# Weight tiles laid out by the host in the order in which the kernel loads them

## The chip, the cores and the metric

The kernel runs on the eight cores of one Trainium2 chip, one program on all of them with different data, and nothing passes between the cores. Each core has five engines: PE (TensorE, the matrix multiply), ACT (ScalarE), DVE (VectorE), POOL (GpSimd) and SP (SyncE), and 16 DMA engines that move data between the memory outside the core and its SBUF. The metric is the device time of the slowest core, in microseconds (us); less is better.

## The reference

Two layers of a diffusion backbone. Each layer is a half-step SwiGLU feed-forward block (FFN), a token mixer, and another FFN; the mixer is a recurrent block (RG-LRU) in layer 0 and grouped-query attention in layer 1. Each of these six steps first normalises and modulates its input.

```python
def sub_in(x, g, m, sidx):
    shift, scale = m[:, sidx, 0], m[:, sidx, 1]
    return rmsnorm(x, g[sidx]) * (1 + scale[:, None, :]) + shift[:, None, :]

def swiglu(h, w_gu, w_down):
    gt, up = jnp.split(h @ w_gu, 2, axis=-1)
    return (jax.nn.silu(gt) * up) @ w_down

m = jax.nn.silu(cvec) @ mod_w[layer] + mod_b[layer]           # modulation, 9 x 1024 numbers a layer
x = x + 0.5 * gate * swiglu(sub_in(x, g, m, 0), ffn_w_gu[layer, 0], ffn_w_down[layer, 0])
x = x + gate * mixer(sub_in(x, g, m, 1))                      # RG-LRU, or attention
x = x + 0.5 * gate * swiglu(sub_in(x, g, m, 2), ffn_w_gu[layer, 1], ffn_w_down[layer, 1])
```

The width is 1024 and the hidden width of the FFN 2816. All inputs and weights are float32. Attention also returns its keys and values, and the recurrent block its last states.

## The kernel before

Each core works on 1024 tokens. The activations `xT` stay in SBUF for the whole program, transposed (features on partitions), in float32. The stages follow one another in the same order on each engine: load and transpose x (eight tiles `xtok` of 128 tokens, two buffers), FFN 0, the recurrent block, FFN 1, FFN 2, attention, FFN 3, and the output.

No weight stays in SBUF. They come through a ring of six **slots** (`s_slot`), each 128 partitions by 4096 bfloat16 elements, 8 KB in a partition, 1 MB in all. A planner (`plan`, in `build_program`) fixes the order of the loads ahead of time: `mod` (a 512-column piece of the modulation weights, 36 loads), `gu` (256 gate and 256 up columns, 44), `dn` (128 columns of the down projection, 32), `win` (8, the recurrent block's input), `wlo`, `wq` and `wo` (7 in all, the recurrent output, the attention input and output). Its second argument is the number of DMAs that fill the slot; each adds 16 to the slot's semaphore, and PE waits for the sum. POOL issues the loads in that order (`pool_program`, L1227 to L1260), each as soon as PE has used what stood in the slot before, so it runs as far ahead as six slots allow. The DMA also casts float32 to bfloat16: 2 MB are read for 1 MB written.

The weights lie in memory as the reference has them, as matrices with rows of 512 to 9216 columns. A slot holds in each partition eight pieces of eight rows (22 for `dn`). So one load of `mod` is 128 x 8 runs of 512 elements (2 KB read, 1 KB written each), one of `gu` is two DMAs of 128 x 8 runs of 256 elements, one of `dn` 128 x 22 runs of 128 elements. The two lines that show this:

```python
POOL.dma_start(out=sv[:, :, g, :], in_=wv[:, :, c0:c0 + 256]).then_inc(s_in, 16)                    # gu, g = 0, 1
POOL.dma_start(out=sl[:, 0:FC * 128].rearrange("p (fc c) -> p fc c", fc=FC), in_=wd[...])           # dn
```

SP issues all other transfers on its own queue, in float32 without a cast: the tiles of x at the start (L1280, runs of 4 KB), the constants of attention (L1285 to L1290) once FFN 2 is done, and for each of eight token tiles the stores of keys and values (`nk`, `nv`, L1293 and L1294, runs of 1 KB) out of two staging buffers `s_kvst`. ACT fills a staging buffer at L846 and waits, from the third tile on, until the stores of two tiles earlier have landed. DVE waits at L1084 for the five constants before it scales the first queries. Queue q1 in the profile is SP's, q0 is POOL's. PE's matmuls stand in L429 (gate and up), L449 (down), L383 and L589 (modulation), L401 (sum of squares), L680 (transposes of x and y), L570 (transposes of queries and keys), L626 to L648 (attention).

Of the kernel before, what the change touches and what calls it, by code (L numbers as in the profile page):

```python
# [12 lines left out]
D = 1024  # L13
DC = 8
# [5 lines left out]
DFF = 2816  # L20
FC = 22
NCH = FC // 2
# [8 lines left out]
SLOT_ELEMS = 4096  # L31
# [37 lines left out]
def build_program():  # L69
    nc = bass.Bass("TRN2", target_bir_lowering=False)  # L70
    PE, ACT, DVE, POOL, SP = nc.tensor, nc.scalar, nc.vector, nc.gpsimd, nc.sync

    def din(name, shape, dt=F32):
        return nc.dram_tensor(name, list(shape), dt, kind="ExternalInput").ap()
# [19 lines left out]
    lru_w_in = din("lru_w_in", [1, D, 2 * D])  # L94
# [5 lines left out]
    lru_w_out = din("lru_w_out", [1, D, D])  # L100
    att_w_qkv = din("att_w_qkv", [1, D, 1536])
    att_q_g = din("att_q_g", [1, HD])
    att_k_g = din("att_k_g", [1, HD])
    att_w_o = din("att_w_o", [1, D, D])
    final_g = din("final_g", [D])
    y_out = dout("y", [T, D])
    st_out = dout("st", [8, D])
# [4 lines left out]
    with stack:  # L112
# [224 lines left out]
        plan(("win", 0), 2)  # L337
        plan(("win", 1), 2)
        for dc in range(DC):
            if 0 < dc < DC - 1:  # L340
                plan(("win", dc + 1), 2)
# [25 lines left out]
        def mod_src(l, ch):  # L367
            return mod_w[l].rearrange("(dc p) f -> p dc f", p=128)[:, :, ch * 512:(ch + 1) * 512]


        def pe_mod(idx):
# [846 lines left out]
        def pool_program():  # L1218
            POOL.wait_ge(gw_zero, 1)
            for hb in range(2):  # L1220
                src = lru_gate_w[0].rearrange("a b (dc h) k j -> h k (a b) dc j", h=2)[hb]
                POOL.dma_start(out=gw[hb * 64:(hb + 1) * 64, :, :, hb * 64:(hb + 1) * 64], in_=src).then_inc(gw_in, 16)
            in_slot = [None] * NSLOT
            for key in loads:
                i, _ = slot_want[key]
                sl, s_in = slots[i], slot_in[i]
                if key == ("wq", 0):  # L1227

                    pass
                if in_slot[i] is not None:  # L1230
                    POOL.wait_ge(*slot_done[in_slot[i]])
                in_slot[i] = key
                kind = key[0]
                if kind == "mod":
                    POOL.dma_start(out=sl[:].rearrange("p (dc f) -> p dc f", dc=DC),  # L1235
                                   in_=mod_src(key[1], key[2])).then_inc(s_in, 16)
                elif kind == "gu":
                    wv = w_gu[key[1] // 2, key[1] % 2].rearrange("(dc p) f -> p dc f", p=128)
                    sv = sl[:].rearrange("p (dc g c) -> p dc g c", dc=DC, g=2)
                    for g in range(2):  # L1240
                        c0 = g * DFF + key[2] * 256
                        POOL.dma_start(out=sv[:, :, g, :], in_=wv[:, :, c0:c0 + 256]).then_inc(s_in, 16)  # L1242
                elif kind == "dn":
                    wd = w_down[key[1] // 2, key[1] % 2].rearrange("(fc p) d -> p fc d", p=128)
                    POOL.dma_start(out=sl[:, 0:FC * 128].rearrange("p (fc c) -> p fc c", fc=FC),  # L1245
                                   in_=wd[:, :, key[2] * 128:(key[2] + 1) * 128]).then_inc(s_in, 16)
                elif kind == "win":
                    win = lru_w_in[0].rearrange("(dc p) f -> p dc f", p=128)
                    sv = sl[:, 0:2048].rearrange("p (dc g c) -> p dc g c", dc=DC, g=2)
                    for g in range(2):  # L1250
                        c0 = g * D + key[1] * 128
                        POOL.dma_start(out=sv[:, :, g, :], in_=win[:, :, c0:c0 + 128]).then_inc(s_in, 16)
                elif kind == "wq":
                    wq = att_w_qkv[0].rearrange("(dc p) f -> p dc f", p=128)
                    POOL.dma_start(out=sl[:].rearrange("p (dc f) -> p dc f", dc=DC),
                                   in_=wq[:, :, key[1] * 512:(key[1] + 1) * 512]).then_inc(s_in, 16)
                else:
                    wo = (lru_w_out if kind == "wlo" else att_w_o)[0].rearrange("(dc p) f -> p dc f", p=128)
                    POOL.dma_start(out=sl[:].rearrange("p (dc f) -> p dc f", dc=DC),
                                   in_=wo[:, :, key[1] * 512:(key[1] + 1) * 512]).then_inc(s_in, 16)  # L1260
# [44 lines left out]
        act_program()  # L1305
        dve_program()
        pool_program()
        sp_program()
    return nc
# [84 lines left out]
```

## Time and profile before

| | us |
|---|---|
| median of 2 runs | 1606.21 |
| lowest and highest | 1597.84, 1614.59 |
| the profiled execution's own time | 1611.57 |
| span of its slowest core (core 0) | 1610.4 |
| spans of the others | 1590.8 to 1609.9 |

How to read it: the page of the profile describes the slowest core. Shares of busy time are means over stages with different limits, so the stages are read one by one. A packet in the DMA rows is one contiguous run that one of the 16 DMA engines moved, and its bytes are those written; for a load with a cast, twice as many are read. A wait is put down to what came last before it ended.

### The profile page before, as it was taken

To read this page: it belongs to the slowest core of one execution; us is meant where nothing else is said; L and a number is where in the kernel's file an instruction comes from. 1 tells how busy PE (TensorE), PEld (TensorE's weight loads), DVE (VectorE), ACT (ScalarE), POOL (GpSimd) and SP (SyncE) were. 2 spreads that over 40 slices of the span, in tenths; PEclk is the share of its full clock that TensorE was granted. 3 is DMA by queue.
4 is the path that set the end of the run, shared out by engine and by line. 5 is a ranking of instruction groups with operands and counts; after the bars stand their busy time and mean duration, and the time that the engine had idled before them with its cause. 6 is when DMAs were issued, how large, how long until landed. Compare 5 with 4: busy or idle time off the path is not lost.

```text
span 1610.4 us, 20605 instructions; the slowest of 8 cores (1590.8 to 1610.4 us)
## 1 busy us (share of the span) xinstructions
PE 1365.4 (85%) x7126; PEld 656.6 (41%) x7254; DVE 566.6 (35%) x835; ACT 624.1 (39%) x1063; POOL 174.8 (11%) x186
## 2 busy tenths in 40 slices
PE   2599999766644799999799999968799987999994
PEld 2244444323321344444344444335455533444442
DVE  3321111159996422111231211169444533211114
ACT  1621110389983611110331110188688925111006
POOL 2112011011110021111101011102000000110100
PEclk7699999987766899999999999977688998999997
DMA  9999956669992589769936658487900023665502
GB/s 166 166 150 147 99 55 62 92 82 139 140 125 27 79 108 141 68 55 91 102 41 75 59 51 86 58 133 105 152 1 1 1 34 46 78 63 54 55 0 105
DMA packets 256652, 132.57 MB, mean 82 GB/s; under 512 B 116584, under 2 KB 254496, under 8 KB 256552
## 3 DMA queue, kind: packets, MB, share of 16 engines
q0 software_dynamic: 248160, 119.29, 64.5%
q1 hardware_dynamic: 8392, 11.95, 2.3%
q8 instruction: 62, 1.02, 0.3%
q14 instruction: 38, 0.31, 0.1%
HBM read 244.18 MB, written 6.32 MB: 156 GB/s over the span
## 4 chain that ended last, share of the span: by engine, by line
PE 72%; DVE 13%; ACT 6%; issue 5%; DMA 3%; DVEq 0%; SPq 0%; ACTq 0%
PE ps L429 38%; PE ps L449 19%; PE ps L474 4%; PE ps L648 3%; PE ps L626 3%; PE ps L644 3%; DMA s_xtok<-xin 2%; ACT s_hT L737 2%; DVE s_xc L1017 2%; DVE s_xn L954 1%; DVE s_qkv L1084 1%; DVE s_iu L1034 1%; DVE s_iu L1043 1%; DVE s_iu L1040 1%; ACT s_sq L719 1%
## 5 line engine op out<-in xcount | busy, mean ns | idle before, releaser
L429 PE MATMUL ps<-s_hT,s_slot 128*128 128x512 bf16 x2754 | 614.6, 383 | 40.4 <-ACT s_hT L737 37.2
L429 PEld LDWEIGHTS ps<-s_hT,s_slot 128*128 128x128 bf16 x2816 | 276.4, 98 | 372.9 <-issue 48.9
L449 PE MATMUL ps<-s_act,s_slot 128*128 128x512 bf16 x1380 | 303.1, 379 | 5.5 <-DVE s_act L987 4.0
L757 ACT ACTIVATE s_sg<-ps 128x512 f32<-128x512 f32 x176 | 104.6, 597 | 484.8 <-PE ps L429 484.7
L987 DVE TENSOR_TENSOR s_act<-s_sg,ps 128x512 bf16<-128x512 f32 x176 | 120.9, 688 | 482.8 <-PE ps L429 471.3
L719 ACT ACTIVATE s_sq<-s_xT 128x512 bf16<-128x512 f32 x112 | 61.6, 618 | 378.0 <-PE ps L401 258.8
L449 PEld LDWEIGHTS ps<-s_act,s_slot 128*128 128x128 bf16 x1408 | 137.5, 98 | 171.1 <-issue 5.9
L964 DVE SCALAR_TENSOR_TENSOR s_xT<-ps,s_coefg,s_xT 128x512 f32<-128x512 f32 x96 | 67.6, 746 | 303.2 <-PE ps L449 256.8
L1242 POOL DMA_DIRECT2D s_slot<-ffn_w_gu x88 | 77.1, 887 | 579.7 <-PE ps L429 298.0
L885 ACT ACTIVATE s_PT<-ps,s_maskb 128x512 bf16<-128x512 f32 x192 | 129.1, 687 | 15.3 <-PE ps L626 3.3
L954 DVE TENSOR_TENSOR s_xn<-s_xT,s_rstd 128x512 f32<-128x512 f32 x112 | 76.4, 692 | 66.3 <-ACT s_rstd L728 48.6
L648 PE MATMUL ps<-s_PT,s_ones_b 128*128 128x512 bf16 x192 | 80.8, 421 | 5.2 <-ACT s_PT L885 4.2
L1149 DVE RECIPROCAL s_rec<-ps 128x512 f32<-128x512 f32 x16 | 53.7, 3358 | 83.3 <-PE ps L648 83.3
L1245 POOL DMA_DIRECT2D s_slot<-ffn_w_down x32 | 42.9, 1342 | 365.9 <-PE ps L429 296.2
L626 PE MATMUL ps<-s_qT,s_kT 128*128 128x256 bf16 x384 | 80.8, 297 | 0.0
L737 ACT ACTIVATE s_hT<-s_xn,s_coef 128x512 bf16<-128x512 f32 x96 | 73.1, 807 | 10.7 <-DVE s_xn L954 10.6
L644 PE MATMUL ps<-s_PT,s_Vt 128*128 128x512 bf16 x177 | 74.4, 420 | 0.1
L518 PE MATMUL ps<-s_xcb,s_gw 128*128 128x512 bf16 x63 | 25.8, 584 | 56.7 <-ACT s_xcb L783 56.7
L502 PE MATMUL ps<-s_hT,s_slot 128*128 128x512 bf16 x249 | 60.3, 403 | 12.6 <-ACT s_hT L737 11.7
L626 PEld LDWEIGHTS ps<-s_qT,s_kT 128*128 128x128 bf16 x384 | 40.6, 106 | 54.9 <-issue 40.1
L1235 POOL DMA_DIRECT2D s_slot<-mod_w x36 | 31.7, 888 | 242.3 <-PE ps L383 102.4
L556 PE MATMUL ps<-s_slot,s_hT 128*128 128x512 bf16 x186 | 48.3, 424 | 11.2 <-ACT s_hT L737 10.6
(142 smaller groups left out, 945.8 us busy)
## 6 DMA issues: line engine op xcount, KB each, us to landing
s_slot<-ffn_w_gu POOLq DMA_DIRECT2D x88, 512.0 KB, 11.7
s_slot<-mod_w POOLq DMA_DIRECT2D x36, 1024.0 KB, 14.8
s_slot<-ffn_w_down POOLq DMA_DIRECT2D x32, 704.0 KB, 10.1
s_xtok<-xin SPq DMA_DIRECT2D x8, 512.0 KB, 7.7
s_slot<-lru_w_in POOLq DMA_DIRECT2D x16, 256.0 KB, 7.7
y<-s_ytok SPq DMA_DIRECT2D x8, 512.0 KB, 2.6
s_slot<-att_w_qkv POOLq DMA_DIRECT2D x3, 1024.0 KB, 10.7
s_slot<-lru_w_out POOLq DMA_DIRECT2D x2, 1024.0 KB, 13.2
```

Source lines behind the costliest of these rows:

```text
L429: mm = PE.matmul(ps[b][:], sv[:, dc, g, jj * 128:(jj + 1) * 128], hT[:, dc, half(tt)], start=(dc == 0), stop=(dc == DC - 1))
L449: mm = PE.matmul(ps[bb[tt]][:], sv[:, fc, :], act[:, fc, half(tt)], start=(fc == 0), stop=(fc == FC - 1))
L626: mm = PE.matmul(ps[b][:, j * 256:(j + 1) * 256], kT[:, g, kc * 128:(kc + 1) * 128], qT[:, g * 4 + hp * 2 + j, sg_ * SEG:(sg_ + 1) * SEG], ...
L644: mo = PE.matmul(ps[bo][:], Vt[:, kc, g * HD:(g + 1) * HD], PT[i % 4][:], start=(kc == 0), stop=(kc == KC - 1))
L648: ms = PE.matmul(ps[bs][:], ones_b[:], PT[i % 4][:], start=(kc == 0), stop=(kc == KC - 1))
L719: ACT.activation(out=sq[i % 4][:], in_=xT[:, dc, half(tt)], func=AF.Square).then_inc(squared[s], 1)
L737: ACT.activation(out=hT[:, dc, half(tt)], in_=xn[i % 2][:], func=AF.Identity, bias=coef[:, 1, dc:dc + 1], scale=coef[:, 0, dc:dc + 1]).the ...
L757: ACT.activation(out=sg[k % 4][:], in_=p[:], func=AF.Silu).then_inc(silu_at[f], 1)
L885: ACT.activation(out=PT[i % 4][:], in_=p[:], func=AF.Exp, bias=mb[:, col:col + 1], scale=SCALE).then_inc(p_at, 1)
L954: DVE.tensor_tensor(out=xn[i % 2][:], in0=xT[:, dc, half(tt)], in1=rstd[:, half(tt)], op=ALU.mult).then_inc(xn_at[s], 1)
L987: DVE.tensor_tensor(out=act[:, ch * 2 + jj, half(tt)], in0=sg[k % 4][:], in1=p[:], op=ALU.mult).then_inc(prod_at[f], 1)
L1242: POOL.dma_start(out=sv[:, :, g, :], in_=wv[:, :, c0:c0 + 256]).then_inc(s_in, 16)
```

## The change

The host lays each weight out as the slots want it, one block of 128 partitions by up to 4096 elements for each load. In SBUF every slot holds the same bytes at the same places as before. Every load is now one DMA with one run in each partition: 16 KB read and 8 KB written for `mod`, `gu`, `wlo`, `wq` and `wo`, 11 KB and 5.5 KB for `dn`, 8 KB and 4 KB for `win`. Loads of `gu` and `win` are one DMA where they were two, so the planner counts 16 where it counted 32. Nothing else moves: the order of the loads, what POOL waits for ahead of each, and the programs of PE, ACT, DVE and SP are the same. The host's work is outside the measured time.

```diff
-    mod_w = din("mod_w", [2, D, 9 * D])
+    mod_w = din("mod_w", [2, 18, 128, SLOT_ELEMS])
-    w_gu = din("ffn_w_gu", [2, 2, D, 2 * DFF])
-    w_down = din("ffn_w_down", [2, 2, DFF, D])
+    w_gu = din("ffn_w_gu", [2, 2, NCH, 128, SLOT_ELEMS])
+    w_down = din("ffn_w_down", [2, 2, DC, 128, FC * 128])
...
-                plan(("gu", f, ch), 2)
+                plan(("gu", f, ch), 1)
...
                 if kind == "mod":
-                    POOL.dma_start(out=sl[:].rearrange("p (dc f) -> p dc f", dc=DC),
-                                   in_=mod_src(key[1], key[2])).then_inc(s_in, 16)
+                    POOL.dma_start(out=sl[:], in_=mod_w[key[1], key[2]]).then_inc(s_in, 16)
                 elif kind == "gu":
-                    wv = w_gu[key[1] // 2, key[1] % 2].rearrange("(dc p) f -> p dc f", p=128)
-                    sv = sl[:].rearrange("p (dc g c) -> p dc g c", dc=DC, g=2)
-                    for g in range(2):
-                        c0 = g * DFF + key[2] * 256
-                        POOL.dma_start(out=sv[:, :, g, :], in_=wv[:, :, c0:c0 + 256]).then_inc(s_in, 16)
+                    POOL.dma_start(out=sl[:], in_=w_gu[key[1] // 2, key[1] % 2, key[2]]).then_inc(s_in, 16)
                 elif kind == "dn":
-                    wd = w_down[key[1] // 2, key[1] % 2].rearrange("(fc p) d -> p fc d", p=128)
-                    POOL.dma_start(out=sl[:, 0:FC * 128].rearrange("p (fc c) -> p fc c", fc=FC),
-                                   in_=wd[:, :, key[2] * 128:(key[2] + 1) * 128]).then_inc(s_in, 16)
+                    POOL.dma_start(out=sl[:, 0:FC * 128], in_=w_down[key[1] // 2, key[1] % 2, key[2]]).then_inc(s_in, 16)
```

`win`, `wq`, `wlo` and `wo` are changed in the same way. On the host, each weight is reshaped and transposed once, for example:

```diff
+                  ffn_w_gu=lay(ffn_w_gu, (2, 2, 8, 128, 2, NCH, 256), (0, 1, 5, 3, 2, 4, 6),
+                               (2, 2, NCH, 128, SLOT_ELEMS)),
```

POOL's queue at the start of the program, before the change (the line, what is written and read, the shape of the destination with its runs, and how many such in a row):

```order
L1222 DMA s_gw<-lru_gate_w 64x32x64 x2
L1235 DMA s_slot<-mod_w 128x8x512 x5
L1242 DMA s_slot<-ffn_w_gu 128x8x256 x2
L1235 DMA s_slot<-mod_w 128x8x512
L1242 DMA s_slot<-ffn_w_gu 128x8x256 x2
```

and the same place after it:

```order
L1219 DMA s_gw<-lru_gate_w 64x32x64 x2
L1229 DMA s_slot<-mod_w 128x4096 x5
L1231 DMA s_slot<-ffn_w_gu 128x4096
L1229 DMA s_slot<-mod_w 128x4096
L1231 DMA s_slot<-ffn_w_gu 128x4096
```

Each slot is one DMA with one run a partition; the order is the same, and so is the load of `s_gw`.

POOL's queue around attention, before:

```order
L1255 DMA s_slot<-att_w_qkv 128x8x512 x3
L1264 DMA s_Vt<-cv 128x4x256
L1235 DMA s_slot<-mod_w 128x8x512 x6
L1259 DMA s_slot<-att_w_o 128x8x512 x2
L1242 DMA s_slot<-ffn_w_gu 128x8x256 x22
```

and after:

```order
L1237 DMA s_slot<-att_w_qkv 128x4096 x3
L1245 DMA s_Vt<-cv 128x4x256
L1229 DMA s_slot<-mod_w 128x4096 x6
L1241 DMA s_slot<-att_w_o 128x4096 x2
L1231 DMA s_slot<-ffn_w_gu 128x4096 x11
```

The 22 DMAs of the gate and up weights of the last FFN have become 11, and `s_Vt` stands where it stood.

## Rows read from the trace of the kernel before

**Rows 1.** The page of the profile: parts 1, 2 and 3, slowest core

```profile
PE 1365.4 (85%) x7126; PEld 656.6 (41%) x7254; DVE 566.6 (35%) x835; ACT 624.1 (39%) x1063; POOL 174.8 (11%) x186
...
DMA packets 256652, 132.57 MB, mean 82 GB/s; under 512 B 116584, under 2 KB 254496, under 8 KB 256552
...
q0 software_dynamic: 248160, 119.29, 64.5%
...
q8 instruction: 62, 1.02, 0.3%
```

**Rows 2.** The page, part 5: line, engine, tiles, count, busy us, mean ns, idle before, releaser

```profile
L429 PE MATMUL ps<-s_hT,s_slot 128*128 128x512 bf16 x2754 | 614.6, 383 | 40.4 <-ACT s_hT L737 37.2
...
L449 PE MATMUL ps<-s_act,s_slot 128*128 128x512 bf16 x1380 | 303.1, 379 | 5.5 <-DVE s_act L987 4.0
...
L1242 POOL DMA_DIRECT2D s_slot<-ffn_w_gu x88 | 77.1, 887 | 579.7 <-PE ps L429 298.0
```

**Rows 3.** Waits of the whole run: us in total, times, longest us

```profile
PE ps L680 <- DMA s_xtok<-xin: 27.2, 7, 12.6
```

**Rows 4.** The chain of waits, first 78 us: start us, us, what

```profile
5.89 3.86 DMA s_xtok<-xin
...
13.43 15.00 DMA s_xtok<-xin
...
30.59 8.05 DMA s_xtok<-xin
...
40.80 7.62 DMA s_xtok<-xin
...
74.10 3.90 PE ps L429 x9
```

**Rows 5.** The DMA view, 7.5 to 9 us

```profile
DMA packets 130, 0.48 MB, mean 322 GB/s; under 512 B 12, under 2 KB 12, under 8 KB 130
```

**Rows 6.** The DMA view, 28.5 to 31 us

```profile
DMA packets 389, 0.40 MB, mean 159 GB/s; under 512 B 2, under 2 KB 389, under 8 KB 389
```

**Rows 7.** The DMA view, queues, 32.5 to 34.5 us: packets, MB, share of 16 engines

```profile
q1 hardware_dynamic: 107, 0.42, 62.5%
q0 software_dynamic: 117, 0.12, 47.6%
```

**Rows 8.** The DMA view, issues of the first 30 us: count, size, median us to landing

```profile
s_slot<-mod_w POOLq DMA_DIRECT2D x5, 1024.0 KB, 38.7
...
s_slot<-ffn_w_gu POOLq DMA_DIRECT2D x2, 512.0 KB, 53.6
```

**Rows 9.** The DMA view, issues from 1040 to 1075 us

```profile
s_slot<-mod_w POOLq DMA_DIRECT2D x3, 1024.0 KB, 25.9
...
s_maskadd<-maskadd SPq DMA_DIRECT2D x1, 24.0 KB, 13.1
```

**Rows 10.** Timeline of DVE, 1064 to 1071 us: start us, us, what, idle before

```profile
1069.67 1.66 DVE L1084 SCALAR_TENSOR_TENSOR s_qkv<-s_qkv,s_ssq,s_qg 128x128 f32<-128x128 f32 x6 [0.17 <-DVE s_ssq L1079]
```

**Rows 11.** The DMA view, 1107 to 1110 us

```profile
nv<-s_kvst SPq DMA_DIRECT2D x1, 128.0 KB, 1.8
```

**Rows 12.** The DMA view, 1124 to 1126 us

```profile
nv<-s_kvst SPq DMA_DIRECT2D x1, 128.0 KB, 7.9
```

**Rows 13.** Timeline of the POOL queue, 960 to 1350 us

```profile
1116.00 0.87 POOL L1259 DMA_DIRECT2D s_slot<-att_w_o  x1 [19.51 <-PE ps L556]
...
1120.20 6.12 POOL L1242 DMA_DIRECT2D s_slot<-ffn_w_gu  x7 [1.23 <-PE ps L556]
```

**Rows 14.** Timeline of the SP queue, 0 to 1700 us

```profile
1124.62 0.64 SPq L1294 DMA_DIRECT2D nv<-s_kvst  x1
```

**Rows 15.** Timeline of ACT, 1110 to 1150 us

```profile
1132.58 0.63 ACT L846 ACTIVATE s_kvst<-s_qkv 128x512 f32<-128x512 f32 x1 [3.14 <-DMA nv<-s_kvst]
...
1135.85 0.60 ACT L852 ACTIVATE s_qT<-ps 128x512 bf16<-128x512 f32 x1 [2.33 <-PE ps L570]
...
1141.34 0.20 ACT L870 ACTIVATE s_nbias<-s_bm 128x1 f32<-128x1 f32 x1 [1.91 <-DVE s_bm L1136]
```

More of the change, by code:

```diff
@@ L99, in build_program @@
     lru_lambda = din("lru_lambda", [1, 2, D])
-    lru_w_out = din("lru_w_out", [1, D, D])
-    att_w_qkv = din("att_w_qkv", [1, D, 1536])
+    lru_w_out = din("lru_w_out", [2, 128, SLOT_ELEMS])
+    att_w_qkv = din("att_w_qkv", [3, 128, SLOT_ELEMS])
     att_q_g = din("att_q_g", [1, HD])
     att_k_g = din("att_k_g", [1, HD])
-    att_w_o = din("att_w_o", [1, D, D])
+    att_w_o = din("att_w_o", [2, 128, SLOT_ELEMS])
     final_g = din("final_g", [D])
@@ L336, in build_program @@
         plan_ffn(0)
-        plan(("win", 0), 2)
-        plan(("win", 1), 2)
+        plan(("win", 0), 1)
+        plan(("win", 1), 1)
         for dc in range(DC):
             if 0 < dc < DC - 1:
-                plan(("win", dc + 1), 2)
+                plan(("win", dc + 1), 1)
             for m in mods[MOD_AT_LRU[dc]:MOD_AT_LRU[dc + 1]]:
@@ L1247, in pool_program @@
                 elif kind == "win":
[L1248 to L1252, printed above, removed]
+                    POOL.dma_start(out=sl[:, 0:2048], in_=lru_w_in[key[1]]).then_inc(s_in, 16)
                 elif kind == "wq":
-                    wq = att_w_qkv[0].rearrange("(dc p) f -> p dc f", p=128)
@@ L1255, in pool_program @@
-                    POOL.dma_start(out=sl[:].rearrange("p (dc f) -> p dc f", dc=DC),
-                                   in_=wq[:, :, key[1] * 512:(key[1] + 1) * 512]).then_inc(s_in, 16)
-                else:
-                    wo = (lru_w_out if kind == "wlo" else att_w_o)[0].rearrange("(dc p) f -> p dc f", p=128)
-                    POOL.dma_start(out=sl[:].rearrange("p (dc f) -> p dc f", dc=DC),
-                                   in_=wo[:, :, key[1] * 512:(key[1] + 1) * 512]).then_inc(s_in, 16)
+                    POOL.dma_start(out=sl[:], in_=att_w_qkv[key[1]]).then_inc(s_in, 16)
+                elif kind == "wlo":
+                    POOL.dma_start(out=sl[:], in_=lru_w_out[key[1]]).then_inc(s_in, 16)
+                else:
+                    POOL.dma_start(out=sl[:], in_=att_w_o[key[1]]).then_inc(s_in, 16)
@@ L1334 @@
     nc = _NC_CACHE["nc"]
-    shared = dict(mod_w=f(mod_w), mod_b=f(mod_b), norm_g=f(norm_g), ffn_w_gu=f(ffn_w_gu), ffn_w_down=f(ffn_w_down),
-                  lru_w_in=f(lru_w_in), lru_conv_w=f(lru_conv_w), lru_conv_b=f(lru_conv_b), lru_gate_w=f(lru_gate_w),
-                  lru_gate_b=f(lru_gate_b), lru_lambda=f(lru_lambda), lru_w_out=f(lru_w_out), att_w_qkv=f(att_w_qkv),
-                  att_q_g=f(att_q_g), att_k_g=f(att_k_g), att_w_o=f(att_w_o), final_g=f(final_g),
+    lay = lambda a, shape, order, out: f(f(a).reshape(shape).transpose(order)).reshape(out)
+    shared = dict(mod_w=lay(mod_w, (2, 8, 128, 18, 512), (0, 3, 2, 1, 4), (2, 18, 128, SLOT_ELEMS)),
+                  mod_b=f(mod_b), norm_g=f(norm_g),
+                  ffn_w_gu=lay(ffn_w_gu, (2, 2, 8, 128, 2, NCH, 256), (0, 1, 5, 3, 2, 4, 6),
+                               (2, 2, NCH, 128, SLOT_ELEMS)),
+                  ffn_w_down=lay(ffn_w_down, (2, 2, FC, 128, 8, 128), (0, 1, 4, 3, 2, 5), (2, 2, DC, 128, FC * 128)),
+                  lru_w_in=lay(lru_w_in, (8, 128, 2, 8, 128), (3, 1, 0, 2, 4), (DC, 128, 2048)),
+                  lru_conv_w=f(lru_conv_w), lru_conv_b=f(lru_conv_b), lru_gate_w=f(lru_gate_w),
+                  lru_gate_b=f(lru_gate_b), lru_lambda=f(lru_lambda),
+                  lru_w_out=lay(lru_w_out, (8, 128, 2, 512), (2, 1, 0, 3), (2, 128, SLOT_ELEMS)),
+                  att_w_qkv=lay(att_w_qkv, (8, 128, 3, 512), (2, 1, 0, 3), (3, 128, SLOT_ELEMS)),
+                  att_q_g=f(att_q_g), att_k_g=f(att_k_g),
+                  att_w_o=lay(att_w_o, (8, 128, 2, 512), (2, 1, 0, 3), (2, 128, SLOT_ELEMS)), final_g=f(final_g),
                   ident=np.eye(128, dtype=np.float32))
```

6 lines of the change are left out of this document (1 added, 5 removed).

## The prediction

> **What bounds the kernel now.** I read the page first. PE is busy 1365 of 1610 us, and the DMA engines look busy too: POOL's queue q0 carries 248160 packets and 119 MB at 64.5% of the 16 engines' span [rows 1]. One could think that the loads bound the kernel. The page's part 5 says otherwise: PE sat idle 40.4 us ahead of its gate and up matmuls (L429), 37.2 of them for `s_hT`, an activation, and 5.5 us ahead of L449, 4.0 of them for `s_act` [rows 2]. So the FFNs, where most of the weights go, wait for a slot at most 3.2 + 1.5 us in all. POOL's own row shows why: ahead of the loads of `gu` it sat idle 579.7 us, mostly until PE had emptied a slot [rows 2]. The weights wait for PE, not PE for the weights.
>
> Then I looked where any transfer stands on the path. The waits of the whole run have one large such row: PE's transposes of x waited 27.2 us for `s_xtok` [rows 3]. The chain of the first 78 us shows it in order: x travels in pairs of tiles, whose waits are 3.86, 15.00, 8.05 and 7.62 us, the last one ends at 48.4, and the first gate matmul starts at 74.10 [rows 4]. The first pair was gone before weights were on the way; the other three share the engines with the first six slots. A second place is attention, where SP's small transfers run beside slot loads: ACT waits 3.14 us for a store of values before it fills the staging buffer for the eighth tile [rows 15].
>
> **The change, part by part.** *POOL's issues.* The 88 DMAs of `gu` cost 887 ns each [rows 2]; 44 of them go, 39 us of POOL, all under its idle 579.7 us. Without this cover it would cost nothing either, being a saving. Worth 0.
>
> *The loads themselves.* How much faster is a long run? Between 28.5 and 31 us only weights moved, in runs of 1 KB written and 2 KB read: 389 packets in 2.5 us over 16 engines, 103 ns each, at 159 GB/s written and so 318 read [rows 6]. Between 7.5 and 9 us only x moved, runs of 4 KB without a cast, at 322 GB/s [rows 5]. So by bytes read `mod` already moves as fast as the longest runs that the trace has, and in bulk a 16 KB run should cost eight times a 2 KB one, 0.82 us. Bounds: 0.75 us if runs of 16 KB reached some 350 GB/s, an estimate a tenth above [rows 5]; 1.25 us if they go as the instruction queue q8, whose 62 packets of 1.02 MB took 0.3% of 16 x 1610 us [rows 1]. I take 0.82. The runs of `gu` and `dn` are shorter and gain more, but PE does not wait for them [rows 2]; after the start the answer is 0 for all of FFN 0 to 3 and the recurrent block.
>
> The Trainium skill has a rule here. Its page "Perfetto Trace Analysis", section "DMA Optimizations", says that transfers under 2 KB pay an overhead each and that larger ones raise the throughput; by that rule the loads speed up. The trace agrees only for runs shorter than those of `mod`: there 318 GB/s read stand against 322 for runs of 4 KB [rows 5, 6].
>
> *Who shares with them.* This is the part that can cost. In 32.5 to 34.5 us both queues were active, and the 16 engines moved 107 packets of SP and 117 of POOL [rows 7]: one for one, by count, though one of SP's carried 4 KB and one of POOL's read 2. x got two thirds of the bytes. After the change one of SP's packets of 4 KB alternates with one of POOL's that reads 16 KB, and x gets a fifth.
>
> At the start: six slots of 2 MB read are 128 x 6 runs, 48 to an engine. The three later pairs of x are 3 x 256 runs, also 48 to an engine. An x packet alone takes 16 x 1.5 us / 130 = 0.18 us [rows 5]. One of each takes 0.82 + 0.18 = 1.00 us, so 48 take 48 us. They begin at about 14 us, after the second pair is issued at 13.43 [rows 4], so x is there at about 61, after 48.4 + 2 (the last transposes) = 50.5 before. That it can't be much later has its own reason: by then all 12.6 + 3.1 MB are read, at 322 GB/s in 49 us. Cost: **+10 us**. The first `gu` lands about 12.9 + 53.6 = 66 us before [rows 8] and about 61 after, in both cases ahead of its use at 74; what is late next is only x, and with it `s_sq`, `s_hT` and the first gate matmul, 23.6 us behind. Bounds: 0 if the shares stay as they are, and 48 x (1.25 + 0.18) = 69 us, x at 83, for +32.
>
> [...]
>
> *Constants of attention.* Three `mod` loads are issued at 1041 and took 25.9 us, to 1068; the last of the five constants, `s_maskadd`, took 13.1, to 1055 [rows 9]; DVE needs them at 1069.67 [rows 10]. If the long runs push the constants to the end of that burst, they land at about 1068. Cost 0, with 2 us to spare; upper bound +5.
>
> *Stores of keys and values.* A store alone lands in 1.8 us [rows 11]; with slots on the way it took 7.9 [rows 12]. From 1116 POOL issues two `wo` and four `gu` slots [rows 13], 48 long runs to an engine or 39 us. The pair of stores of the sixth tile is issued until 1124.62 [rows 14], and landed at 1132.5, for which ACT waited 3.14 us at L846 [rows 15]. The pair is 16 packets to an engine. Alternating with 0.82 us each they need 16 us and, with the 2 us of a lone store, land at about 1143: +10. Behind L846 on ACT stand `s_Vt`, `s_qT`, `s_kT` of the eighth tile and `s_nbias` at 1141.34; before, ACT idled 2.33 us behind it for PE [rows 15], and about as much ahead of `s_nbias`. So of the 10 about **+6.5** reach the scores. Bounds 0 and +12.
>
> *Sum*: 10 + 0 + 6.5 = +16.5 us on a span of 1610.4 and a profiled time of 1611.57, which is 5.4 above the median. Against the median: 1606.2 + 16.5 = **1622.7 us**, 1.0% slower.
>
> **The rivals.** *Nothing to see (1606).* The engines cut long runs, or serve the queues by bytes. Then x keeps its two thirds, and loads that PE doesn't wait for are quicker. For it: [rows 2], and that no packet of POOL's queue longer than 4 KB is in this trace, so no row shows such a one beside x. Against it: the one for one of [rows 7]. Range of its own 1602 to 1612.
>
> *Faster (1598).* The weights gain so much that x is hardly disturbed, or the engine serves SP while a long run is in flight. The most that can be had is from the first pair: 13.43 - 5.89 = 7.5 us for a pair with nothing beside it [rows 4]. Three more would end at 36, 14.5 us earlier than 50.5. Half of it gives 1599, with the 3.14 us of ACT 1596; all gives 1589. Against it: 322 against 318 GB/s, there is no throughput left to win [rows 5, 6]. It decides when a pair of x takes under 10 us while slots are loading.
>
> *Much slower (1660).* A lone store takes 1.8 us and one beside slots 7.9 [rows 11, 12], which is more than eight turns at 0.1 us explain: something of POOL's queue, some 50 packets, goes first. If that is counted in packets, all 48 long runs go ahead of x: 39 us to about 54, then three pairs at 7.5, x at 76, +26. The stores of tile six would land behind the burst at 1159, +26 again, the constants +2: 1606 + 54 = 1660. It decides when nothing of x moves for over 20 us. The packet of 1.25 us gives about as much.
>
> **How the numbers follow.** Turns by packet, +16.5: chance 0.42. Nothing to see: 0.27. Faster: 0.17. Much slower: 0.14. The likeliest is 1622. Its own range, with one of its two terms missing or half as large again, is 1612 to 1632. For eight in ten the range must take in the unchanged case and most of the faster one, and reach some way to the slow one: 1594 to 1642. About 2% (32 us) is what a measurement of this kernel can tell from no change. Faster by that needs 1574, below even the whole 14.5 + 3.1 us: 0.02. Slower by that needs 1638: nearly all of the much slower case, and a little of the likeliest: 0.13. Within 2%: 0.85.
>
> **What would show it.** In the profile after, POOL's packets should number 128 for each of 127 loads, about 16000, plus those of `s_gw` and `s_Vt`, and almost none under 2 KB otherwise; if they number many more, runs are cut. In the first 60 us, the chain's three later waits for `s_xtok` should be near 15 us each and L429 should start near 84; L429 near 74 says that shares hold, near 60 that x is free. ACT's wait at L846 should be near 13 us and `s_nbias` near 6.5 us later relative to the stage's start. In both queues' rows the packet counts should stay one for one while both are active. What would make the whole wrong is a wait for a slot in an FFN, which would mean that loads had got slower, or a load of `gu` that takes longer than the 14.0 us in which PE uses one up (614.6 us of L429 over 44 slots [rows 2]).

## The result, and the profile after

The kernel after takes 1624.22 us (median of 11 runs) against 1613.64 us for the kernel before (10 runs beside it). The ratio is 1.011, with a 95% interval from 1.006 to 1.016. In a second comparison, on a chip where every run of the kernel before stood at 1598 to 1601 us, it was 1622.75 us to 1599.19 us, a ratio of 1.0146 (1.0131 to 1.0161). The medians are over all runs; the ratios, and every time below that is given for one or two runs, leave out those in which the cores of one die ran some per cent longer at a lower granted clock (the others of the first comparison have means of 1622.9 and 1605.0 us). The change made the kernel slower by 1.1 to 1.5%.

The page of the kernel after (now of core 5, the slowest) answers to [rows 1]:

```profile
span 1630.3 us, 20681 instructions; the slowest of 8 cores (1609.0 to 1630.3 us)
...
PE 1366.8 (84%) x7254; PEld 653.1 (40%) x7254; DVE 566.2 (35%) x835; ACT 619.5 (38%) x1063; POOL 70.5 (4%) x134
...
DMA packets 31436, 132.56 MB, mean 81 GB/s; under 512 B 9256, under 2 KB 13024, under 8 KB 20200
...
q0 software_dynamic: 22944, 119.28, 43.2%
```

POOL's queue moves the same 119.28 MB in 22944 packets, where it took 248160, and occupies 43.2% of the engines' span instead of 64.5%. No run was cut: 11236 packets have 8 KB or more (31436 less 20200), and the 87 full slots of 128 runs account for 11136 of them. By this page the loads have improved on every count. The time has not, and part 5 of the page says why the improvement is worth nothing, as [rows 2] did before: line, tiles, count, busy time, mean ns, idle before, releaser.

```profile
L426 PE MATMUL ps<-s_hT,s_slot 128*128 128x512 bf16 x2816 | 620.4, 383 | 36.4 <-ACT s_hT L734 36.4
...
L446 PE MATMUL ps<-s_act,s_slot 128*128 128x512 bf16 x1408 | 304.5, 379 | 4.0 <-DVE s_act L984 4.0
...
L1231 POOL DMA_DIRECT2D s_slot<-ffn_w_gu x44 | 23.3, 530 | 618.3 <-PE ps L426 327.7
```

PE's idle time ahead of the gate and up matmuls is 36.4 us, all for `s_hT`, and POOL sits idle 618.3 us ahead of its 44 loads of `gu`. A load of POOL's costs 530 ns to issue, not 887, and this too is under its idle time. From part 6, the loads with their size and time to landing:

```profile
s_slot<-ffn_w_gu POOLq DMA_DIRECT2D x44, 1024.0 KB, 10.0
s_slot<-mod_w POOLq DMA_DIRECT2D x36, 1024.0 KB, 15.9
s_slot<-ffn_w_down POOLq DMA_DIRECT2D x32, 704.0 KB, 7.3
```

A `dn` load lands in 7.3 us, from 10.1, and a whole `gu` slot in 10.0; `mod`, whose runs were the longest, went from 14.8 to 15.9. PE waits for none of them.

The loss is where SP's transfers run beside the slots. The chain of waits of core 0 over the first 95 us, which answers to [rows 4]:

```profile
5.89 4.05 DMA s_xtok<-xin
...
14.07 25.23 DMA s_xtok<-xin
...
41.46 12.94 DMA s_xtok<-xin
...
56.55 10.24 DMA s_xtok<-xin
...
90.95 4.47 PE ps L426 x10
```

The three later pairs of x are waited for 25.23, 12.94 and 10.24 us, where it was 15.00, 8.05 and 7.62. The last lands at 66.8 instead of 48.4, and the first gate matmul starts at 91.0 instead of 74.1, 16.9 us later. The other seven cores are 15 to 19 us later.

The second place is attention. The waits of core 5, the slowest (who waited for whom, in total, times, longest):

```profile
PE ps L677 <- DMA s_xtok<-xin: 44.6, 8, 15.2
...
ACT s_kvst L843 <- DMA nv<-s_kvst: 11.0, 1, 11.0
...
DVE s_qkv L1081 <- DMA s_maskadd<-maskadd: 7.0, 1, 7.0
```

ACT waits 11.0 us at L843 for the stores of values, against 0 to 3.2 us on the cores before, and DVE waits 7.0 us for the constants, which none did. The stores that SP issued from 1136 to 1140 us on core 0 took this long to land:

```profile
nk<-s_kvst SPq DMA_DIRECT2D x2, 128.0 KB, 16.8
nv<-s_kvst SPq DMA_DIRECT2D x2, 128.0 KB, 23.4
```

It was 7.9 us beside short runs [rows 12] and 1.8 alone [rows 11].

One thing is needed to read the first ratio: the kernel before ran at 1598 us in some executions and at 1613 in others, and its profiled execution is one of the latter. There cores 0 and 1 took 147 us for the scores of attention (1139.8 to 1286.8 us) and the other six 130. The stretch from 1165 to 1293 us of the kernel before on core 0 and on core 2 (busy us and count of PE, its weight loads, DVE, ACT and POOL, then the granted clock, the DMA share and GB/s):

```profile
1165.00:1293.00 128.00, 122.63 (x656) 69.58 (x667) 60.77 (x31) 111.99 (x167) 0.00 (x0) 0.88 0.01 2
```

```profile
1165.00:1293.00 128.00, 123.25 (x716) 70.19 (x715) 62.62 (x37) 107.95 (x167) 0.00 (x0) 0.97 0.01 1
```

The granted clock was 0.88 of 2.4 GHz on core 0 and 0.97 on core 2, with PE about equally busy. In the kernel after, on core 0:

```profile
1165.00:1293.00 128.00, 122.52 (x736) 72.90 (x748) 64.87 (x33) 120.75 (x187) 0.00 (x0) 0.99 0.03 7
```

Here it was 0.99, and the scores took 128 us. (On core 2 and after the change the stretch runs on past the scores; from 1165 to 1265 us, inside them in all three, the clock was 0.85, 1.00 and 1.00.) So the span of core 0 did not grow (1610.4 to 1609.0), though its start was 16.9 us later. Core 5, which had no such loss before, went from 1593.6 to 1630.3, and that is more than the change costs: from its first gate matmul to its first query matmul it took 990.0 us against 981.5 before, with a granted clock of 0.77 from 525 to 560 us where core 0 had 0.99. In the second comparison, where the kernel after took 981.6 us for this and the kernel before ran at 1599, the cost is 23.6 us.

### The profile page after: what moved, and what is told of

The parts are those of the page before. It is cut to its first block, busy times and chain, and to the rows that moved or that the text cites. A ratio compares the mean times of both kernels' runs of the same rounds, so it can differ in the third digit from the quotient of the medians.

```text
span 1630.3 us, 20681 instructions; the slowest of 8 cores (1609.0 to 1630.3 us)
## 1 busy us (share of the span) xinstructions
PE 1366.8 (84%) x7254; PEld 653.1 (40%) x7254; DVE 566.2 (35%) x835; ACT 619.5 (38%) x1063; POOL 70.5 (4%) x134
## 2 busy tenths in 40 slices
DMA packets 31436, 132.56 MB, mean 81 GB/s; under 512 B 9256, under 2 KB 13024, under 8 KB 20200
## 3 DMA queue, kind: packets, MB, share of 16 engines
q0 software_dynamic: 22944, 119.28, 43.2%
## 4 chain that ended last, share of the span: by engine, by line
PE 72%; DVE 11%; DMA 7%; ACT 5%; issue 4%; SPq 0%; DVEq 0%; ACTq 0%
PE ps L426 38%; PE ps L446 19%; PE ps L471 4%; DMA s_xtok<-xin 3%; PE ps L623 3%; PE ps L641 3%; PE ps L645 3%; DMA s_maskadd<-maskadd 2%; DVE s_xc L1014 2%; ACT s_hT L734 1%; DVE s_xn L951 1%; DMA nv<-s_kvst 1%; DVE s_iu L1031 1%; DVE s_iu L1040 1%; DVE s_iu L1037 1%
## 5 line engine op out<-in xcount | busy, mean ns | idle before, releaser
L426 PE MATMUL ps<-s_hT,s_slot 128*128 128x512 bf16 x2816 | 620.4, 383 | 36.4 <-ACT s_hT L734 36.4
L426 PEld LDWEIGHTS ps<-s_hT,s_slot 128*128 128x128 bf16 x2816 | 276.8, 99 | 374.1 <-issue 52.8
L961 DVE SCALAR_TENSOR_TENSOR s_xT<-ps,s_coefg,s_xT 128x512 f32<-128x512 f32 x96 | 67.7, 746 | 308.4 <-PE ps L446 264.5
L882 ACT ACTIVATE s_PT<-ps,s_maskb 128x512 bf16<-128x512 f32 x192 | 124.5, 687 | 3.7 <-PE ps L623 3.0
L623 PE MATMUL ps<-s_qT,s_kT 128*128 128x256 bf16 x384 | 74.6, 278 | 3.9 <-ACT s_kT L865 3.9
L499 PE MATMUL ps<-s_hT,s_slot 128*128 128x512 bf16 x256 | 65.0, 419 | 11.7 <-ACT s_hT L734 11.7
L645 PE MATMUL ps<-s_PT,s_ones_b 128*128 128x512 bf16 x192 | 74.0, 386 | 0.0
L677 PE MATMUL ps<-s_ident,s_xtok 128*128 128x128 f32 x64 | 15.5, 424 | 44.6 <-DMA s_xtok<-xin 44.6
L398 PE MATMUL ps<-s_sq,s_ones_b 128*128 128x512 bf16 x112 | 41.0, 397 | 13.4 <-ACT s_sq L716 3.1
L1231 POOL DMA_DIRECT2D s_slot<-ffn_w_gu x44 | 23.3, 530 | 618.3 <-PE ps L426 327.7
## 6 DMA issues: line engine op xcount, KB each, us to landing
s_slot<-mod_w POOLq DMA_DIRECT2D x36, 1024.0 KB, 15.9
```

The lines of the kernel that those rows point to most:

```text
L426: mm = PE.matmul(ps[b][:], sv[:, dc, g, jj * 128:(jj + 1) * 128], hT[:, dc, half(tt)], start=(dc == 0), stop=(dc == DC - 1))
L623: mm = PE.matmul(ps[b][:, j * 256:(j + 1) * 256], kT[:, g, kc * 128:(kc + 1) * 128], qT[:, g * 4 + hp * 2 + j, sg_ * SEG:(sg_ + 1) * SEG], ...
L645: ms = PE.matmul(ps[bs][:], ones_b[:], PT[i % 4][:], start=(kc == 0), stop=(kc == KC - 1))
L882: ACT.activation(out=PT[i % 4][:], in_=p[:], func=AF.Exp, bias=mb[:, col:col + 1], scale=SCALE).then_inc(p_at, 1)
L961: DVE.scalar_tensor_tensor(out=xT[:, do, half(tt)], in0=p[:], scalar=coefg[:, do:do + 1], in1=xT[:, do, half(tt)], op0=ALU.mult, op1=ALU.a ...
```

## The experiments

**Runs of 2 KB in the new layout.** The host's tiles stay, and each load is still one DMA for a slot, but each partition's 4096 elements are cut into eight pieces with 16 unused elements behind each, so that a load reads eight runs again (`mod`, `gu`, `wq`, `wlo`, `wo`; `dn` and `win` keep one run). This separates the length of the runs from everything else that the change did.

```diff
+RUNS, RUN = 8, 512
+PADDED = [128, RUNS, RUN + 16]
-    mod_w = din("mod_w", [2, 18, 128, SLOT_ELEMS])
+    mod_w = din("mod_w", [2, 18] + PADDED)
...
-                    POOL.dma_start(out=sl[:], in_=mod_w[key[1], key[2]]).then_inc(s_in, 16)
+                    POOL.dma_start(out=sl[:].rearrange("p (r e) -> p r e", r=RUNS), in_=mod_w[key[1], key[2]][:, :, 0:RUN]).then_inc(s_in, 16)
```

> The kernel after, but the host pads each slot of 4096 elements to eight pieces of 512 + 16, so that a load reads eight runs of 2 KB in each partition (mod, gu, wq, wlo, wo; dn and win stay one run). Theory (the two queues take turns run by run): x gets its old share back. The last transpose of x is at about 50 us on core 0 as in the kernel before (68 in the kernel after), the first gate matmul at about 74 (91), the eighth tile's wait for its staging buffer on ACT is 0 to 3 us (10 to 11), no wait for the constants, ratio to before 0.995 to 1.005. Rival (the new layout itself is slower, by where the tiles lie in memory or by one DMA for a slot instead of two): nothing of this comes back, the first gate matmul stays near 91 and the ratio near 1.011.

Measured: 1599.94 us against 1600.12, ratio 0.9999 (0.9988 to 1.001). The matmuls of gate and up on core 0 (count, duration min/median/max, first and last start):

```profile
L428 PE MATMUL ps<-s_hT,s_slot x2754: 376/379/634, 76.3 to 1478.7; 128*128 128x512 bf16 x197
```

They begin at 76.3 us. Its waits for DMAs:

```profile
PE ps L679 <- DMA s_xtok<-xin: 28.8, 7, 13.6
...
ACT s_kvst L845 <- DMA nv<-s_kvst: 0.4, 1, 0.4
```

ACT waits 0.4 us for the stores. All of the loss is gone with the long runs, so neither the new place of the tiles in memory nor the single DMA for a slot costs anything that this comparison can tell.

**Runs of 4 KB and 8 KB.** The same with four pieces (shown) and with two of 2048 elements.

```diff
-RUNS, RUN = 8, 512
+RUNS, RUN = 4, 1024
```

> The same with four pieces of 1024 + 16, runs of 4 KB read. Theory: a turn of POOL costs 0.2 us instead of 0.1, 48 turns 5 us more than runs of 2 KB: last transpose of x near 55, first gate matmul near 79. Rival (layout): near 68 and 91, as with any length of run. Rival (only runs above some size matter, such as 8 KB written): as with runs of 2 KB.

> The same with two pieces of 2048 + 16, runs of 8 KB read. Theory: a turn of POOL costs 0.4 us, 48 turns 15 us more than runs of 2 KB: last transpose of x at 62 to 65, near the end of all loads of the start, which caps it at about 68. First gate matmul at 86 to 90. Rival (layout): 68 and 91. Rival (size limit of 8 KB written): as with runs of 2 KB, 50 and 74.

The first gate matmul on core 0 with 4 KB, with 8 KB and with 16 KB (the kernel after):

```profile
L428 PE MATMUL ps<-s_hT,s_slot x2754: 376/379/634, 77.7 to 1478.9; 128*128 128x512 bf16 x197
```

```profile
L428 PE MATMUL ps<-s_hT,s_slot x2754: 376/379/634, 86.3 to 1492.0; 128*128 128x512 bf16 x197
```

```profile
L426 PE MATMUL ps<-s_hT,s_slot x2754: 376/379/634, 91.0 to 1491.9; 128*128 128x512 bf16 x197
```

| read in one run (times in us) | last transpose of x, core 0 | first gate matmul | ACT's wait for the stores, all cores | wait for the constants | one time |
|---|---|---|---|---|---|
| 2 KB | 52.0 | 76.3 | 0 to 0.9 | none | 1599.1 |
| 4 KB | 54.4 | 77.7 | 1.5 to 3.8 | none | 1600.6 |
| 8 KB | 63.6 | 86.3 | 4.0 to 6.5 | 1.8 to 7.0 | 1612.9 |
| 16 KB | 68.4 | 91.0 | 8.3 to 11.7 | 0 to 7.4 | 1624.2 (median) |

Both expectations held: 54.4 for "near 55", 63.6 for "62 to 65". The cost grows with the length of a run, no single step holds all of it, and 4 KB is still nearly free. From 8 to 16 KB the last transpose moves by 4.8 us only, where it moved by 9.2 from 4 to 8 KB: with 8 KB x had landed at 62.0, ahead of the sixth slot (69.0), and with 16 KB at 66.8, as late as the burst itself (66.3).

**POOL held in attention.** The kernel after, and POOL lets SP's transfers go first at two places:

```diff
+                if key == ("mod",) + mods[30]:
+                    POOL.wait_ge(attc_in, 80)      # the five constants
+                if key == ("wo", 0):
+                    POOL.wait_ge(kv_out[1], 96)    # the stores of the sixth tile
```

> The kernel after, and POOL waits at two places: ahead of the first modulation load of attention until the five constants have landed, and ahead of the first wo load until the stores of the sixth tile have landed. The start is untouched. Theory: both waits of attention go, ACT's of 8 to 11 us at its staging buffer and DVE's of 0 to 7.4 us for the constants; first score matmul 2 to 3 us sooner on cores 0, 2 and 4, up to 10 sooner on cores 3 and 5, so 5 to 10 us on the slowest core; ratio to before 1.005 to 1.011 with the start's 17 us still in it. Rival (the stores are slow by themselves, or the held loads come too late for PE): the waits stay, or PE waits for s_slot in attention.

Measured: 1616.21 us, ratio 1.0104 (1.008 to 1.0128) to the same runs of the kernel before (1600.12) as the padded kernels. Waits of core 3, where the kernel after lost 7.4 and 11.0 us:

```profile
PE ps L677 <- DMA s_xtok<-xin: 45.6, 8, 16.3
...
POOL s_slot L1245 <- DMA nv<-s_kvst: 29.3, 1, 29.3
...
POOL s_slot L1233 <- DMA s_maskadd<-maskadd: 9.2, 1, 9.2
```

Now it is POOL that waits, 29.3 and 9.2 us, and nobody waits for POOL; the start's wait for x is still there with 45.6 us. From the first gate matmul to the first score on core 3 it was 1064.8 us before, 1074.8 after and 1066.6 here. What stays against the kernel before beside it, 16.1 us, is the start; of the 23.6 us of the next comparison attention's share is then 7.5 us (6.5 if the two times, 1622.75 and 1616.21, are compared as they stand).

**The kernel after again**, beside the three that follow.

> The kernel after, unchanged, timed beside the kernel before on the chip of this call. In the call before this one the kernel before ran at 1600 us, where in the first comparison half of its runs stood at 1613. Theory (the long runs cost about 17 us at the start and 2 to 10 in attention, and what hid some of it in the first comparison was the clock of two cores of the kernel before): 1619 to 1626 against about 1600, ratio 1.012 to 1.016, all eight cores with the first gate matmul at 89 to 93 us. Rival (the true loss is the 1.1% and no more, with before at 1606 to 1613): ratio 1.006 to 1.011.

Measured: 1622.75 us against 1599.19, ratio 1.0146 (1.0131 to 1.0161), first gate matmul at 91.8 to 94.8 us on the eight cores, up to 2 us beyond the 93 expected. Time and ratio are the theory's; the rival's are excluded.

**Eight buffers for x.** With two buffers x comes in pairs, and each waits for transposes. This kernel has a buffer for each of the eight tiles, in SBUF that the FFN uses only later, and SP issues all of x at once.

```diff
-        xtok = [sb(f"xtok{i}", [128, D], F32, es) for i in range(2)]
+        xtok = [sb(f"xtok{i}", [128, D], F32, es) for i in range(8)]
...
-                if tc >= 2:
-                    for hf in range(2):
-                        _, s_full, n = whole(("xi", tc - 2, hf))
-                        SP.wait_ge(s_full, n)
-                SP.dma_start(out=xtok[tc % 2][:], in_=xin[tc * 128:(tc + 1) * 128, :]).then_inc(xtok_in[tc % 2], 16)
+                SP.dma_start(out=xtok[tc][:], in_=xin[tc * 128:(tc + 1) * 128, :]).then_inc(xtok_in[tc], 16)
```

> The kernel after with eight buffers for x, so that SP issues all eight tiles at once at 6 us and no tile waits for a transpose. Weights run beside them from about 14 us. Theory (turns run by run): some 38 of 64 packets of x to an engine are still open by then, each behind a run of 0.82 us: x is there at 50 to 54 (last transpose), first gate matmul at 74 to 78, that is 15 us sooner than in the kernel after. Rival (a long run only delays the first packet of a transfer, by its fixed latency, and then x flows): x there at 25 to 30, first gate matmul at 60 to 66.

Here the theory's expectation missed. The last transpose of x stands at 26.6 us, not at 50 to 54. That is the rival's number for x, though not for the gate matmuls, which begin at 69.1 and which it had at 60 to 66:

```profile
L426 PE MATMUL ps<-s_hT,s_slot x2754: 376/379/634, 69.1 to 1474.0; 128*128 128x512 bf16 x197
```

The time, of one run, was 1601.6 us. Was the theory wrong? The two queues from 17 to 20 us on core 0 (packets, MB, share of the 16 engines):

```profile
q1 hardware_dynamic: 247, 0.90, 88.0%
q0 software_dynamic: 252, 0.03, 16.3%
```

The turns are still one for one, 252 to 247. But POOL's 252 packets carry 0.03 MB. They are the 4096 runs of 256 bytes of the gate weights `s_gw`, which POOL issues ahead of the slots. I had left them out: x spent its turns beside them, and each cost next to nothing.

**The same, with the gate weights last.** The only difference from the last kernel is that POOL issues `s_gw` behind the first six slots. Nobody needs it before 330 us.

```diff
-            for hb in range(2):
...
-                POOL.dma_start(out=gw[hb * 64:(hb + 1) * 64, :, :, hb * 64:(hb + 1) * 64], in_=src).then_inc(gw_in, 16)
             in_slot = [None] * NSLOT
             for key in loads:
+                if key == loads[NSLOT]:
+                    for hb in range(2):
...
+                        POOL.dma_start(out=gw[hb * 64:(hb + 1) * 64, :, :, hb * 64:(hb + 1) * 64], in_=src).then_inc(gw_in, 16)
```

> The run x8_long, with one thing moved: POOL issues the two loads of the recurrent block's gate weights (s_gw, 4096 runs of 256 bytes read, needed only at 330 us) behind the first six slots instead of ahead of them. In x8_long x was in at 26.6 and not at 50 to 54; its rows show 226 packets of POOL beside 227 of x in 14 to 17 us, and 252 beside 247 in 17 to 20, but they were the tiny runs of s_gw. Theory (one for one by count, whatever the size): with s_gw out of the way x alternates with runs of 16 KB, some 50 turns of 1.0 us, last transpose of x at 50 to 60, first gate matmul at 74 to 84. Rival (with all eight tiles queued x flows beside long runs): x in by 26 as in x8_long.

The stretches of 10 to 14 us, when the first slot had just begun, of 17 to 20 and of 26 to 35 us:

```profile
q0 software_dynamic: 71, 0.58, 87.5%
q1 hardware_dynamic: 74, 0.25, 18.7%
```

```profile
q0 software_dynamic: 62, 0.39, 81.7%
q1 hardware_dynamic: 59, 0.18, 20.2%
```

```profile
q0 software_dynamic: 178, 1.24, 73.3%
q1 hardware_dynamic: 177, 0.61, 28.0%
```

71 to 74, 62 to 59, and 178 to 177: now x alternates with the long runs, and from their first microseconds on. If a turn were several runs, say nine of some 0.8 us, x would have stood nearly still for 7 us when the slots began; it moved 0.25 MB, some 60 packets, in the first 4. Its last transpose is at 62.3 us, 2 us beyond the range of the theory, against the rival's 26, and the first gate matmul follows, 0.8 us beyond its range:

```profile
L426 PE MATMUL ps<-s_hT,s_slot x2754: 376/379/634, 84.8 to 1486.2; 128*128 128x512 bf16 x197
```

84.8 us, 15.7 later than 69.1, from the place of two transfers, 1 MB read, in a queue. The time of its one run was 1613.9 us.

**POOL held until x is in.** Eight buffers, `s_gw` first as it was, and POOL waits for the last tile of x ahead of its first slot.

```diff
             in_slot = [None] * NSLOT
+            POOL.wait_ge(xtok_in[7], 16)
             for key in loads:
```

> The same, and POOL waits for the last tile of x before it issues the first slot. Theory: x alone moves at 320 GB/s and is there at 22 to 24; six slots of 2 MB read follow, 39 us, so the sixth (the first gate and up weights) lands at about 63 and the first gate matmul starts at 63 to 66, 9 to 11 us sooner than in the kernel before and 26 sooner than in the kernel after; total 1592 to 1600 with attention's waits still in it. PE now waits for s_slot at L426. Rival (layout slower by itself): gate matmul beyond 70.

Measured, one run: 1603.2 us. x is in at 26.4 to 30.7 us, and the first gate matmul stands at 68.0 to 73.2 us on the cores, 68.4 on core 0: hardly sooner than without the wait (69.1). The expectations of 63 to 66 us and of 1592 to 1600 us in all both missed: x was in at 25.4 us on core 0, not at 22 to 24, PE's chain ran over the loads of `mod_w` (waits of 19.4 to 22.4 us in all), and on core 0 the sixth slot landed at 67.7, 42 us after x.

**With the waits of attention too.** The last kernel and the edit of hold_att together.

> x in eight buffers, POOL held until x is in, and the two waits of POOL in attention as in hold_att: nothing of SP's runs beside a long run. Theory: all losses of the change are gone and the start gains: first gate matmul at 63 to 66, no wait of ACT at the staging buffer over 1 us, none for the constants; 1588 to 1593 us, ratio to before 0.992 to 0.996. Rival (other costs of long runs, in the FFNs or the recurrent block): ratio above 0.997.

Two runs took 1594.46 and 1595.53 us, 0.3 and 0.2% under the kernel before beside them (1599.19); that is too few for an interval. The expectation, 1588 to 1593 us and a ratio up to 0.996, missed, and the ratio of 0.997 to 0.998 is the rival's, who put it down to other costs of long runs. The rows speak against that: from the first gate matmul to the first query matmul core 0 took 981.3 us against 982.3 before, the other cores 980.5 to 983.0 against 981.0 to 983.0, and neither ACT at the staging buffer nor DVE for the constants has a wait left. What is missing is at the start: the first gate matmul stands at 67.0 to 73.2 us, not at 63 to 66.

**Eight buffers with short runs.** The kernel before with the edit of x8_long.

> The kernel before (its own layout, short runs) with eight buffers for x. Theory: x is in at 24 to 28 as in x8_long, since both meet s_gw first; then the six slots, whose bytes move at the same rate in either layout, 290 to 320 GB/s read, so the first gate matmul is at 66 to 71 as in x8_long (69.1), and attention has its old waits of 0 to 3 us: 1591 to 1597. Rival (long runs move more bytes a second once they are alone): more than 3 us behind x8_long at the first gate matmul.

One run, 1598.0 us, 1 us above the range expected; the last transpose of x at 25.5 us and the first gate matmul at 70.2 on core 0, 1.1 us behind x8_long, and 70.0 to 75.8 over the cores against 67.8 to 72.3. Core by core it is 1.0 to 4.8 us behind, over the rival's 3 us on two of eight. From 30 to 60 us only slots move in both. With long runs, then with short ones:

```profile
DMA packets 670, 4.92 MB, mean 164 GB/s; under 512 B 71, under 2 KB 71, under 8 KB 71
```

```profile
DMA packets 4850, 4.68 MB, mean 156 GB/s; under 512 B 75, under 2 KB 4847, under 8 KB 4847
```

164 GB/s written against 156: with nothing of SP's beside them, long runs move 5% more.

**The best version, in both layouts.** All three edits (eight buffers for x, POOL held for x, POOL held in attention), and the six modulation loads inside FFN 0 and 1 stand one chunk later in the plan and in PE's and DVE's programs, so that the first gate and up slot is the fifth load.

```diff
-                if f in MOD_AT_FFN and ch < 6:
-                    plan(("mod",) + mods[MOD_AT_FFN[f] + ch], 1)
+                if f in MOD_AT_FFN and 0 < ch < 7:
+                    plan(("mod",) + mods[MOD_AT_FFN[f] + ch - 1], 1)
```

> The run all_long, and the six modulation loads inside FFN 0 and 1 stand one chunk later, so that the first gate and up weights are the fifth load and not the sixth. Theory: PE's wait at the first gate matmul is for that slot, which lands one load, 7 us, sooner: first gate matmul at 60 to 66 (67 to 73 in all_long), 1586 to 1590 us, ratio to before 0.991 to 0.995. Rival (the modulation of x, not the slot, sets the start by then): no change against all_long, 1594.

> The same three edits (eight buffers for x, POOL's waits, modulation loads one chunk later) on the kernel before with its short runs. Theory: with nothing of SP's beside the slots the layout makes no difference, within 3 us of best_long. Rival (long runs are worth something where slots are on the path, at the start): best_long is faster by 3 us or more. Other rival (they cost): best_short is faster.

Measured: long 1592.5 us (12 runs), ratio to before 0.9919 (0.9876 to 0.9962); short 1594.38 us (10 runs), ratio 0.9932 (0.9884 to 0.998). The intervals are wide because the kernel before stood at 1598 and at 1613 here too; to its 1598 the two are 0.4% and 0.3% faster. Gate matmuls of core 0 with long runs:

```profile
L426 PE MATMUL ps<-s_hT,s_slot x2752: 376/379/634, 65.0 to 1467.3; 128*128 128x512 bf16 x197
```

65.0 us, 2.0 sooner than in all_long, not 7, and 62.7 to 68.7 over the cores; the time is above the expected 1586 to 1590 us. Waits for a slot in the first kernel, core 7:

```profile
PE ps L380 <- DMA s_slot<-mod_w: 15.3, 3, 5.3
```

What PE still waits for is `mod_w`, the modulation of x. In all_long PE had waited 3.9 to 6.3 us for the slot of `gu` on four cores (1, 2, 4 and 7), and on the others for `s_hT`; here none waits for the slot. So the slot and the modulation set the start together, and moving the one gave little. The two layouts differ by 1.9 us, within the 3 us of the expectation, with long ahead.

## Why the prediction was right, and where it was not

The forecast was 1622.7 us and 1.0% slower, within a range of 1594 to 1642; measured were 1624.2 us and 1.1%, and 1.5% in the second comparison. The mechanism was right, but that the number came so close was luck: the terms were off by 7 us, and the time that they were added to by as much the other way.

*PE does not wait for weights, so faster loads are worth 0.* Right: L426 waits only for `s_hT`.

*A long run is no faster by bytes.* Nearly: 0.82 us was expected for 16 KB, and x8_long gives 4.89 MB of POOL's in 30 us, about 600 runs of 8 KB written, so 30 x 16 / 600 = 0.80 us. The 5% over short runs is the gain. The rule of the Trainium skill that larger transfers raise the throughput ("Perfetto Trace Analysis", section "DMA Optimizations") holds here, but weakly: with 5% for `mod` and `gu` together, and with 7.3 against 10.1 us to landing for `dn`, whose runs had been the shortest. None of it reached the time.

*The queues take turns run by run.* Right. In the kernel after on core 0, from 47 to 54 us:

```profile
q0 software_dynamic: 134, 0.97, 80.4%
q1 hardware_dynamic: 135, 0.49, 22.7%
```

134 to 135. x8_gates_last shows it with 178 to 177, and the four lengths of run show its price. The Trainium skill ("DMA: Bandwidth & Descriptors", section "Queues, rings and completion order") has each engine take turns between its queues as well, but there a turn is what it calls a packet, typically 9 to 17 descriptors, of which each moves one run. The trace agrees with the turns; their unit in this case was a single run, since x moved 74 packets beside 71 in the first 4 us of the slots in x8_gates_last.

*The start costs 10 us.* This term failed: it cost 16.9 on core 0 and 15 to 19 on the others. Two steps of it were wrong. The first is a slip: "x is there at about 61" is a landing (14 + 48 = 62), and the 50.5 that it is set against is the end of the last transposes. Landing against landing it is 62 - 48.4 = 13.6 us. The second is "They begin at about 14 us". From 14 to 18 us there was this:

```profile
q0 software_dynamic: 656, 0.47, 88.6%
q1 hardware_dynamic: 11, 0.05, 3.4%
```

Only 11 packets of x moved in these 4 us, beside 656 of POOL, mostly the tail of `s_gw`. So here the turns were not one for one, although the third tile of x had been issued at 12.1 and the fourth at 14.1 us; beside the same tiny runs x8_long has 247 to 252, and why x got so few here no run shows. With 48 turns from 18 us on, at the 1.0 us worked out and found in x8_gates_last (from 10 us on, 48.6 turns in the 50.7 us until x was in), x is in at 66, and it was at 66.8. The step "it can't be much later" was wrong with it: it took 322 GB/s for all of the burst, which ends at 57, and the sixth slot landed at 66.3, half a microsecond ahead of x. The three waits came as 25.23, 12.94 and 10.24 us, where near 15 each was expected: the first took most of it. That x8_long missed has the same cause, `s_gw` left out of the account.

*Constants of attention, 0, at most 5.* It failed upward: 0 on cores 0, 2 and 4, 0.8 to 1.7 on three, 7.4 and 7.0 us on cores 3 and 5. The mechanism was right: on all eight cores the last constant landed 0.7 to 0.9 us behind the third `mod` load. The step that failed is the end of that burst, "25.9 us, to 1068". 25.9 is the median of three loads; the third alone, in the trace of the kernel before:

```profile
s_slot<-mod_w POOLq DMA_DIRECT2D x1, 1024.0 KB, 30.7
```

It was issued at 1043.0 and landed at 1073.7, 4 us after DVE needed the constants. So there was no margin of 2 us, and what the term would cost hung on how long the burst took: from 25 us (core 0) to 35 us (core 3) in the kernel after, which no run here explains.

*Stores of keys and values, 6.5.* This term was too large in two places. The pair of the sixth tile landed about as worked out, 17.4 us after its issue on core 0 for 18.4, but ACT came to the wait later than before (it had idled 4.10 us for PE's transposes, where it was 1.18), so the wait was 8.3 to 11.7 us, not 13, and ended 6.5 us later after the first query matmul on core 0, not 10. And the idle time behind it took up more than the 3.5 us that the term allowed: `s_nbias` followed the refill of the buffer after 8.8 us before [rows 15] and after 3.0 now. From the first query matmul to the first score, less the constants, core 0 lost 2.6 us and the eight cores 1.6 to 4.4. The scores then took 128.0 to 129.3 us, where six cores had taken 130 before, so that part of it came back; no run shows why. Constants and stores together cost 6.5 to 7.5 us, as hold_att shows. That this is near the number given to the stores alone is luck.

*What wasn't in the sum.* The sum was +16.5 us on the median of the runs shown, 1606.2, which held one run at 1598 and one at 1614. The kernel after lost 23.6 us against 1599, and 17.9 against the mean of a mixture like the one shown. So the terms were 7 us too small, and the base was 7 us above the 1599 us of the kernel before in the runs where none of its cores was granted less. These two cancel. Why cores 0 and 1 were granted less in some executions no run here explains.

*The rivals.* Nothing to see, and faster, are excluded by the ratio; "much slower", with x behind the whole burst, by the turns.

## What to carry to other kernels

Before you make transfers longer, look for what else is on the DMA engines at that time, and whose transfer is on the path: between queues, turns went by the run and not by the byte, so a long run in one queue is a long wait for each small one in the other. When the waits of the profile name no load, a better load can only cost. If the long layout is wanted, keep the issuing engine back at the few places where the other queue is on the path: in attention alone that took the loss from 1.5% to 1.0%. With eight buffers for x, POOL held at the start too and the modulation loads moved, the long layout was 0.4% faster than the kernel before at its 1598 us (0.8% against its mixture), and the short layout with the same edits 0.3%; the layout itself, in the end, was worth about 2 us.

## What the runs showed of the hardware

A burst of 4096 tiny runs ahead of the slots let x through: for 3 us x moved 247 packets beside 252 that read 256 bytes, and took 88% of the engines' time; where x was issued behind the same burst, in the kernel after, it moved 11 packets in 4 us beside 656. Where a transfer stands in a queue changed the start by 15.7 us without a byte more or less. Eight, four, two and one run in a partition for the same slot gave a last transpose of x at 52.0, 54.4, 63.6 and 68.4 us. And in one execution of the kernel before, from 1165 to 1265 us, inside the scores, the granted clock stood at 0.85 on two cores where core 2 had 1.00: 147 us for the scores against 130, beside 23.6 us for the whole change.
